# GpSimd joins the partial sums of a convolution chunk during the next chunk

## The chip, the cores and the metric

The kernel runs on the 8 cores of one Trainium2 chip. Each core computes 128 of the 1024 tokens from its own slice of the inputs; the cores don't exchange anything. The metric is the device time in microseconds (us) of the slowest core, the median of several executions.

## The reference

A decoder trunk of two layers over 1024 tokens of width 1024, in float32: an attention layer and then a convolution layer. The part that matters here is the convolution branch of the second layer:

```
proj = h @ w_in.astype(h.dtype)
a, b, z = jnp.split(proj, 3, axis=-1)
u = a * jax.nn.sigmoid(b)
u = lax.conv_general_dilated(
    u, dw_w.astype(u.dtype)[:, None, :],
    window_strides=(1,), padding=((CONV_WIDTH - 1, 0),),
    dimension_numbers=('NWC', 'WIO', 'NWC'),
    feature_group_count=CONV_CH) + dw_b.astype(u.dtype)
u = jax.nn.silu(_layernorm(u, ln_g, ln_b))
return (u * jax.nn.silu(z)) @ w_out.astype(h.dtype)
```

The convolution is depthwise (each of the 1024 channels has its own 31 taps) and causal. Its output of a channel is the sum of 31 shifted copies of `u`, each scaled with a number of its own, and a bias. The layer norm behind it takes mean and variance over all 1024 channels of a token, so nothing behind the layer norm starts before the last channel is convolved.

## The kernel before, in words

The channels lie on the 128 partitions and the tokens along a row. 1024 channels make 8 chunks (`KC` = 8) of 128 partitions x 128 tokens (160 with the halo). The function `tail` writes one instruction list for each engine; the lists run side by side and meet in semaphores. The order of the work is the order in which these lists are written out.

In the convolution stage the engines share a chunk c like this:

- TensorE multiplies the weights of `b` and `a` for chunk c. Its list is two to three chunks ahead of the convolution, behind a ring of four PSUM areas. Behind the products of chunk c (from c = 3 on) it adds the convolved chunk c - 3 to the sum of the mean (`add_mean`, L1431), for which it waits for the semaphore `s_cv`. Behind chunk 7 come the eight products for `z` (`conv_z`, L1393) with the last three additions to the mean among them: z0 to z3, mean of chunk 5, z4, mean of chunk 6, z5, mean of chunk 7, z6, variance, z7.
- ScalarE takes the sigmoid of `b` of chunk c + 1 (L1584) and then computes the first 13 taps of chunk c (10 for the last chunk), one instruction each (L1547). The first two taps are written to the two accumulators in SBUF, `acc`; the others go to a ring of four tiles `tap`. Ahead of the taps of the last chunk stand a table load (L1501) and the first two SiLUs of `z` (L1552). For a tap it waits until GpSimd has added the tap four places before it.
- GpSimd adds the taps of the ring to the two accumulators in turn (L1642, 11 a chunk, 8 for the last), and at the end of the chunk adds the second accumulator to the first (L1644).
- VectorE computes `u` of the chunk (`gated_input`, L1719) and the other 18 taps (21 for the last chunk), each as a fused multiply and add, L1742 and L1744 for the first two and L1747 for the rest, to two accumulators in PSUM, `dacc`, in turn. After a third of the taps of chunk c it joins the sums of chunk c - 1: `convolved` (L1725) adds a PSUM sum and GpSimd's sum to `cv`, and one tap later `joined` (L1730) adds the second PSUM sum to it and signals `s_cv`. The last chunk is joined right behind its own taps.

Accumulators and `u` exist twice, for even and odd chunks. ScalarE waits for `s_cv` of chunk c - 2 ahead of the taps of chunk c, since its accumulators must be free.

Of the kernel before, what the change touches and what calls it, by code (L numbers as in the profile page):

```python
# [23 lines left out]
ALU = mybir.AluOpType  # L24
# [3 lines left out]
P = 128  # L28
SEQ, DM = 1024, 1024
KC = DM // P  # L30
OWN = SEQ // NCORES
# [88 lines left out]
def wait(eng, sem, value):  # L120

    if value > 0:
        eng.wait_ge(sem, value)
# [1105 lines left out]
ND = [TAPS - n for n in NA]  # L1229
# [7 lines left out]
def tail(nc, a, keep):  # L1237
# [6 lines left out]
    with ExitStack() as ctx:  # L1244
        m = Memory(nc, ctx, "ta")
# [14 lines left out]
        acc = [[m.sb(f"acc{i}{j}", [P, OWN]) for j in range(2)] for i in range(2)]  # L1260
        tap = [m.sb(f"tap{i}", [P, OWN]) for i in range(4)]
        cv = m.sb("cv", [P, KC, OWN])
        cvsq = m.sb("cv_squares", [P, KC, OWN])
        result = m.sb("result", [P, KC, OWN])
        ring = [bank[:, half * HALF:(half + 1) * HALF] for bank in (keep.bank_s, keep.bank_t) for half in range(2)]
# [32 lines left out]
        s_padd = m.sem("tap_added")  # L1298
        s_dtap = m.sem("dve_tap_done")
        s_join = m.sem("first_taps_joined")  # L1300
        s_cv = m.sem("convolved")
# [46 lines left out]
        act_taps = [(c, n) for c in range(KC) for n in range(2, NA[c])]  # L1348
        tap_index = {tap_of: g for g, tap_of in enumerate(act_taps)}
        first_tap = [tap_index[c, 2] for c in range(KC)] + [len(act_taps)]  # L1350

        def tap_added(g):

            return g + 1 + act_taps[g][0]

        def chunk_added(c):

            return first_tap[c + 1] + c + 1

        def dve_taps(c):  # L1360

            return sum(ND[0:c + 1])
# [3 lines left out]
        with nc.Block() as block:  # L1366
            @block.sync
            def _(sp):
                sp.dma_start(pw1[:], a.pw1).then_inc(s_pw1, 16)
                sp.dma_start(p_in[1][:], a.p1).then_inc(s_pw1, 16)  # L1370
                for i in range(W_GATE[0] + KC - 2, W_GATE[0] + KC):
                    w.load(sp, i)
                for i in range(W_GATE[0] + KC, NBLK):
                    w.load(sp, i)
                for c in range(KC):
                    sp.wait_ge(s_x2[1], c + 1)
                    sp.dma_start(a.out[c * P:(c + 1) * P, :], result[:, c, :]).then_inc(s_out, 16)
                sp.wait_ge(s_out, 16 * KC)
# [238 lines left out]
            @block.gpsimd  # L1617
            def _(pool):
                def post_norm(l):
                    n = N[l]  # L1620
                    pool.wait_ge(s_rstd[l], 1)
                    pool.wait_ge(s_x, 16)
                    pool.wait_ge(s_yact[l], KC - DVE_NORM)
                    if l == 1:
                        pool.wait_ge(s_x2[0], KC)
                    for c in range(DVE_NORM, KC):
                        pool.tensor_tensor(y[:, c, 0:n], y[:, c, 0:n], rstd[:, 0:n], ALU.mult).then_inc(s_pnormed[l], 1)
                        pool.wait_ge(s_pnormed[l], c - DVE_NORM + 1)
                        pool.tensor_tensor(x[:, c, 0:n], x[:, c, 0:n] if l == 0 else x2[:, c, HALO:NQ], y[:, c, 0:n], ALU.add).then_inc(s_px1[l], 1)

                pool.memset(warm[:], 1.0).then_inc(s_warm0, 1)  # L1631
                post_norm(0)
                for c in range(KC):

                    sums = acc[c % 2]
                    pool.wait_ge(s_acc0, 2 * (c + 1))
                    for n in range(2, NA[c]):
                        g = tap_index[c, n]
                        pool.wait_ge(s_atap, g + 1)
                        if n >= 4:  # L1640
                            pool.wait_ge(s_padd, tap_added(g - 2))
                        pool.tensor_tensor(sums[n % 2][:], sums[n % 2][:], tap[g % len(tap)][:], ALU.add).then_inc(s_padd, 1)  # L1642
                    pool.wait_ge(s_padd, chunk_added(c) - 1)
                    pool.tensor_tensor(sums[0][:], sums[0][:], sums[1][:], ALU.add).then_inc(s_padd, 1)  # L1644
                post_norm(1)

            @block.vector
            def _(dve):
# [61 lines left out]
                def gated_input(c):  # L1710

                    q = c % 2
                    dve.wait_ge(*product("a", 1, c))
                    dve.wait_ge(s_csig, c + 1)
                    if c >= 2:
                        dve.wait_ge(s_atap, first_tap[c - 1])
                    if c == 0:
                        dve.wait_ge(s_scaled, 2)
                    dve.tensor_tensor(u[q][:], u[0][:] if c == 0 else bank("a", 1, c)[:, 0:NQ], sig[q][:], ALU.mult).then_inc(s_u, 1)  # L1719

                def convolved(c):

                    dve.wait_ge(s_dtap, dve_taps(c))
                    dve.wait_ge(s_padd, chunk_added(c))
                    dve.tensor_tensor(cv[:, c, :], dacc[c % 2][0], acc[c % 2][0][:], ALU.add).then_inc(s_join, 1)  # L1725

                def joined(c):

                    dve.wait_ge(s_join, c + 1)
                    dve.tensor_tensor(cv[:, c, :], cv[:, c, :], dacc[c % 2][1], ALU.add).then_inc(s_cv, 1)  # L1730

                gated_input(0)
                for c in range(KC):
                    q = c % 2
                    dve.wait_ge(s_u, c + 1)
                    if c == 0:
                        dve.wait_ge(s_std[0], 1)
                    for n, k in enumerate(range(NA[c], TAPS)):
                        dst, src, wk = dacc[q][n % 2], u[q][:, 2 + k:2 + k + OWN], chan[:, DWW + k, c:c + 1]
                        if n == 0:  # L1740
                            wait(dve, s_cv, c - 1)
                            dve.tensor_scalar(dst, src, wk, chan[:, DWB, c:c + 1], ALU.mult, ALU.add).then_inc(s_dtap, 1)  # L1742
                        elif n == 1:
                            dve.tensor_scalar(dst, src, wk, None, ALU.mult).then_inc(s_dtap, 1)  # L1744
                        else:
                            dve.wait_ge(s_dtap, dve_taps(c - 1) + n - 1)
                            dve.scalar_tensor_tensor(dst, src, wk, dst, ALU.mult, ALU.add).then_inc(s_dtap, 1)  # L1747
                        if n == ND[c] // 3 and c >= 1:
                            convolved(c - 1)
                        if n == ND[c] // 3 + 1 and c >= 1:  # L1750
                            joined(c - 1)
                    if c + 1 < KC:
                        gated_input(c + 1)
                convolved(KC - 1)
                joined(KC - 1)

                dve.wait_ge(s_mean, KC)
# [173 lines left out]
```

## Time and profile before

| | |
|---|---|
| median of the 3 runs shown | 616.55 us (615.25, 616.55, 692.71) |
| profiled execution | 615.8 us |
| its span, slowest core (core 7) | 614.0 us |
| spans of the 8 cores | 607.7 to 614.0 us |
| busy over the span: TensorE, VectorE, ScalarE, GpSimd | 594.5, 380.3, 267.6, 197.9 us |
| convolution stage on core 7 | 521.3 us (first `u`) to 567.4 us (last join) |

All times of the profile are counted from the start of core 7's span. The last 1.8 us of the execution (615.8 against 614.0) lie around the span. The busy sums are averages over stages with different limits: what counts for a change in the convolution stage is which engine is late in that stage.

### The profile page before, as it was taken

The numbers are of one execution on the slowest core, as the hardware profiler recorded it, in microseconds if no ns is written. First come the engines' busy times: TensorE is split into PE (matmuls) and PEld (weight loads), VectorE is DVE, ScalarE is ACT, GpSimd is POOL, SyncE is SP. The second block draws the span as 40 slices with busy tenths as digits, with TensorE's granted clock in tenths as the row PEclk, the third lists the DMA queues.
The fourth block names the chain that finished last, engine by engine and source line by source line (L and its number), as shares of the span: only waits on it lengthen the run. The fifth ranks groups of instructions, "written<-read, shape, count | busy, mean of one in ns | idle before, by whom it ended". The sixth has DMA issues, their size and how long they took to land. (4 is left out here: it accounts for less than half of the span.)

```text
span 614.0 us, 12573 instructions; the slowest of 8 cores (607.7 to 614.0 us)
## 1 busy us (share of the span) xinstructions
PE 594.5 (97%) x4786; PEld 555.5 (90%) x4786; DVE 380.3 (62%) x955; ACT 267.6 (44%) x689; POOL 197.9 (32%) x219
## 2 busy tenths in 40 slices
PE   8999999999999999999999999999999799998988
PEld 6699899899899899999999999998889798987887
DVE  4768693694694595496397387454552424999432
ACT  5743144243244335326316306257550444888531
POOL 4238234325326317316315325000000100898010
PEclk9999999999999999999999999999999999999999
DMA  8956027008008007107206305364679746776661
GB/s 250 310 170 177 7 69 206 2 31 244 2 6 240 31 1 235 41 1 213 65 0 181 96 0 145 98 180 136 204 207 297 266 139 200 223 222 190 191 212 35
DMA packets 24876, 84.75 MB, mean 138 GB/s; under 512 B 3056, under 2 KB 4848, under 8 KB 24688
## 3 DMA queue, kind: packets, MB, share of 16 engines
q1 hardware_dynamic: 24816, 83.94, 45.9%
q8 instruction: 39, 0.64, 0.4%
q14 instruction: 21, 0.17, 0.1%
HBM read 83.41 MB, written 0.52 MB: 137 GB/s over the span
## 5 line engine op out<-in xcount | busy, mean ns | idle before, releaser
L148 PE MATMUL all_bank_p<-layer_h_hi,all_w_hi 128*128 128x336 f32 (+2 forms) x488 | 167.4, 343 | 1.0 <-DVE layer_h_lo L1127 0.9
L150 PE MATMUL all_bank_p<-layer_h_hi,all_w_lo 128*128 128x336 f32 (+2 forms) x488 | 161.2, 330 | 0.0
L149 PE MATMUL all_bank_p<-layer_h_lo,all_w_hi 128*128 128x336 f32 (+2 forms) x488 | 161.1, 330 | 0.0
L196 POOL TENSOR_TENSOR all_w_lo<-all_w_raw,all_w_hi 128x1024 fp32r<-128x1024 f32 x38 | 90.5, 2382 | 130.3 <-ACT all_w_hi L190 130.3
L148 PEld LDWEIGHTS all_bank_p<-layer_h_hi,all_w_hi 128*128 128x128 f32 x488 | 91.6, 188 | 10.3 <-issue 4.5
L150 PEld LDWEIGHTS all_bank_p<-layer_h_hi,all_w_lo 128*128 128x128 f32 x488 | 91.6, 188 | 5.7
L149 PEld LDWEIGHTS all_bank_p<-layer_h_lo,all_w_hi 128*128 128x128 f32 x488 | 91.7, 188 | 4.8
L830 ACT ACTIVATE at_x_or_values_and_prob<-at_x_or_values_and_prob,at_bias 128x520 f32<-128x520 f32 x32 | 23.4, 730 | 132.8 <-DVE at_bias L1083 132.8
L1018 DVE TENSOR_TENSOR at_rope_parts_or_mixed<-all_bank_p,all_sin 64x160 f32<-64x160 f32 (+3 forms) x120 | 70.2, 585 | 1.6
L959 POOL TENSOR_TENSOR at_keys<-at_rope_parts_or_mixed 128x512 f32<-128x512 f32 (+1 forms) x32 | 34.7, 1094 | 72.7 <-DVE at_rope_parts_or_mixed L1018 72.7
L1015 DVE TENSOR_TENSOR at_rope_parts_or_mixed<-all_bank_p,all_cos 128x512 f32<-128x512 f32 (+2 forms) x38 | 27.9, 735 | 44.3 <-PE all_bank_p L150 38.6
L520 PE MATMUL all_bank_p<-all_h_queries,all_w_raw 128*128 128x160 f32 x352 | 50.5, 300 | 0.0
L520 PEld LDWEIGHTS all_bank_p<-all_h_queries,all_w_raw 128*128 128x128 f32 x352 | 48.3, 190 | 0.0
L1642 POOL TENSOR_TENSOR ta_acc<-ta_acc,ta_tap 128x128 f32<-128x128 f32 x85 | 35.5, 456 | 38.1 <-ACT ta_tap L1547 38.0
L842 ACT ACTIVATE at_x_or_values_and_prob<-all_bank_t,at_rstd_of_keys 128x80 f32<-128x80 f32 (+1 forms) x128 | 30.9, 323 | 36.1 <-PE all_bank_t L570 35.8
L190 ACT ACTIVATE all_w_hi<-all_w_raw 128x1024 fp32r<-128x1024 f32 x40 | 42.1, 1053 | 2.9 <-DMA all_w_raw<-w 2.4
L1747 DVE SCALAR_TENSOR_TENSOR all_bank_o<-ta_u,all_chan,all_bank_o 128x128 f32<-128x128 f32 x131 | 35.8, 347 | 0.0
L850 ACT ACTIVATE at_deep_prob<-all_bank_t,at_rstd_of_keys 64x20 f32<-64x20 f32 x128 | 34.9, 272 | 1.2
L1631 POOL MEMSET ta_warm<- 128x1 f32 x1 | 0.1, 98 | 96.9 <-POOLq L448 96.9
L1547 ACT ACTIVATE ta_tap<-ta_u,all_chan 128x128 f32<-128x128 f32 x85 | 30.0, 394 | 0.7 <-POOL ta_acc L1642 0.3
L1090 DVE TENSOR_SCALAR at_x_or_values_and_prob<-at_x_or_values_and_prob,at_den 128x456 f32<-128x456 f32 x32 | 27.7, 866 | 1.1
L825 ACT ACTIVATE at_v_turned_in<-at_v_turned_in 128x64 f32<-128x64 f32 x16 | 4.1, 257 | 54.5 <-PE all_bank_p L150 30.4
(270 smaller groups left out, 1079.8 us busy)
## 6 DMA issues: line engine op xcount, KB each, us to landing
all_w_raw<-w SPq DMA_DIRECT2D x136, 512.0 KB, 5.1
all_w_raw<-xt SPq DMA_DIRECT2D x8, 512.0 KB, 3.5
at_x_or_values_and_prob<-xk SPq DMA_DIRECT2D x5, 512.0 KB, 8.3
ta_pp_weights<-pw SPq DMA_DIRECT2D x1, 1024.0 KB, 5.1
all_h_queries<-xq SPq DMA_DIRECT2D x1, 640.0 KB, 10.7
all_cos<-xk SPq DMA_DIRECT2D x1, 512.0 KB, 13.3
all_sin<-xk SPq DMA_DIRECT2D x1, 512.0 KB, 13.9
at_deep_prob<-xk SPq DMA_DIRECT2D x1, 512.0 KB, 15.1
```

Source lines behind the costliest of these rows:

```text
L148: pe.matmul(out, lhs[0], rhs[0], start=first, stop=False)
L149: pe.matmul(out, lhs[0], rhs[1], start=False, stop=False)
L150: return pe.matmul(out, lhs[1], rhs[0], start=False, stop=last)
L190: act.activation(self.hi[n % NW][:], self.raw[SPLIT[n] % NRAW][:], ACT.Copy).then_inc(self.s_hi, 1)
L196: eng.tensor_tensor(self.lo[n % NW][:], self.raw[SPLIT[n] % NRAW][:], f(self.hi[n % NW][:]), ALU.subtract).then_inc(self.s_lo, 1)
L520: last = pe.matmul(out[:, 0:NQ], w.whole(i, k), keep.hq[:, k, :], start=k == 0, stop=k == KC - 1)
L842: act.activation(probT[0:rows, s % 2, i * NROW:(i + 1) * NROW], bank_t[0:rows, at + i * NROW:at + (i + 1) * NROW], ACT.Copy, scale=rcol[0: ...
L850: last = act.activation(to, source, ACT.Copy, scale=rcol[rows, r:r + 1])
L959: pool.tensor_tensor(keys[g][:, to], cos_part, sin_part, ALU.add).then_inc(s_rot, 1)
L1018: last = dve.tensor_tensor(by_sub_residue(sin_part[there, 0:n], c), by_age(src[here, 0:n], c), sin[here], ALU.mult)
L1642: pool.tensor_tensor(sums[n % 2][:], sums[n % 2][:], tap[g % len(tap)][:], ALU.add).then_inc(s_padd, 1)
L1747: dve.scalar_tensor_tensor(dst, src, wk, dst, ALU.mult, ALU.add).then_inc(s_dtap, 1)
```

## The change

For every chunk but the last, VectorE no longer joins sums. Its last tap but one reads its PSUM accumulator as before but writes to `cv` in SBUF, and its last tap writes to a new SBUF tile `second_sum` (two of them, for even and odd chunks), since GpSimd doesn't read PSUM. GpSimd then adds three tiles to `cv` of chunk c - 1 (both of its own accumulators and `second_sum`), ahead of its taps 4, 6 and 8 of chunk c, and signals `s_cv` with the third. Its merge of its two accumulators (L1644) stays for the last chunk alone, which VectorE joins as before. VectorE's last tap of chunk c now waits for `s_cv` of chunk c - 2.

```diff
+        second = [m.sb(f"second_sum{i}", [P, OWN]) for i in range(2)]
...
+                def join(c, part):
+                    if part == 0:
+                        pool.wait_ge(s_dtap, dve_taps(c))
+                        pool.wait_ge(s_padd, chunk_added(c))
+                    else:
+                        pool.wait_ge(s_join, 2 * c + part)
+                    other = (*acc[c % 2], second[c % 2])[part]
+                    pool.tensor_tensor(cv[:, c, :], cv[:, c, :], other[:], ALU.add).then_inc(s_join if part < 2 else s_cv, 1)
...
                     for n in range(2, NA[c]):
+                        if c >= 1 and n % 2 == 0 and 4 <= n <= 8:
+                            join(c - 1, n // 2 - 2)
...
-                    pool.wait_ge(s_padd, chunk_added(c) - 1)
-                    pool.tensor_tensor(sums[0][:], sums[0][:], sums[1][:], ALU.add).then_inc(s_padd, 1)
+                pool.wait_ge(s_padd, chunk_added(KC - 1) - 1)
+                pool.tensor_tensor(sums[0][:], sums[0][:], sums[1][:], ALU.add).then_inc(s_padd, 1)
...
+                        to = dst
+                        if c < KC - 1 and n == ND[c] - 2:
+                            to = cv[:, c, :]
+                        if c < KC - 1 and n == ND[c] - 1:
+                            wait(dve, s_cv, c - 1)
+                            to = second[q][:]
...
-                            dve.scalar_tensor_tensor(dst, src, wk, dst, ALU.mult, ALU.add).then_inc(s_dtap, 1)
-                        if n == ND[c] // 3 and c >= 1:
-                            convolved(c - 1)
-                        if n == ND[c] // 3 + 1 and c >= 1:
-                            joined(c - 1)
+                            dve.scalar_tensor_tensor(to, src, wk, dst, ALU.mult, ALU.add).then_inc(s_dtap, 1)
```

What stands on GpSimd before, for the first two chunks (`ta_acc` are its accumulators, `ta_tap` the ring):

```order
L1642 TENSOR_TENSOR ta_acc<-ta_acc,ta_tap 128x128 x11
L1644 TENSOR_TENSOR ta_acc<-ta_acc 128x128
L1642 TENSOR_TENSOR ta_acc<-ta_acc,ta_tap 128x128 x11
L1644 TENSOR_TENSOR ta_acc<-ta_acc 128x128
```

And on GpSimd now, chunk 0, chunk 1 and the first two adds of chunk 2:

```order
L1658 TENSOR_TENSOR ta_acc<-ta_acc,ta_tap 128x128 x13
L1645 TENSOR_TENSOR ta_cv<-ta_cv,ta_acc 128x128
L1658 TENSOR_TENSOR ta_acc<-ta_acc,ta_tap 128x128 x2
L1645 TENSOR_TENSOR ta_cv<-ta_cv,ta_acc 128x128
L1658 TENSOR_TENSOR ta_acc<-ta_acc,ta_tap 128x128 x2
L1645 TENSOR_TENSOR ta_cv<-ta_cv,ta_second_sum 128x128
L1658 TENSOR_TENSOR ta_acc<-ta_acc,ta_tap 128x128 x7
```

A middle chunk had 12 adds on GpSimd and has 14 now; the third join stands behind six taps and two joins of its chunk.

VectorE before, chunk 1 from its first tap to the next `u` (`all_bank_o` holds the PSUM accumulators):

```order
L1742 TENSOR_SCALAR all_bank_o<-ta_u,all_chan 128x128
L1744 TENSOR_SCALAR all_bank_o<-ta_u,all_chan 128x128
L1747 SCALAR_TENSOR_TENSOR all_bank_o<-ta_u,all_chan,all_bank_o 128x128 x5
L1725 TENSOR_TENSOR ta_cv<-all_bank_o,ta_acc 128x128
L1747 SCALAR_TENSOR_TENSOR all_bank_o<-ta_u,all_chan,all_bank_o 128x128
L1730 TENSOR_TENSOR ta_cv<-ta_cv,all_bank_o 128x128
L1747 SCALAR_TENSOR_TENSOR all_bank_o<-ta_u,all_chan,all_bank_o 128x128 x10
L1719 TENSOR_TENSOR ta_u<-all_bank_s,ta_conv_sigmoid 128x160
```

And now:

```order
L1763 TENSOR_SCALAR all_bank_o<-ta_u,all_chan 128x128
L1765 TENSOR_SCALAR all_bank_o<-ta_u,all_chan 128x128
L1768 SCALAR_TENSOR_TENSOR all_bank_o<-ta_u,all_chan,all_bank_o 128x128 x14
L1768 SCALAR_TENSOR_TENSOR ta_cv<-ta_u,all_chan,all_bank_o 128x128
L1768 SCALAR_TENSOR_TENSOR ta_second_sum<-ta_u,all_chan,all_bank_o 128x128
L1735 TENSOR_TENSOR ta_u<-all_bank_s,ta_conv_sigmoid 128x160
```

The two joins are gone from VectorE's chunk, and its last two taps write to SBUF. The lists of TensorE, ScalarE and the DMA queue hold the same instructions in the same order as before.

## Rows read from the trace of the kernel before

**Rows 1.** Page of the profile, core 7: span, and granted clock of TensorE in 40 slices.

```profile
span 614.0 us, 12573 instructions; the slowest of 8 cores (607.7 to 614.0 us)
PEclk9999999999999999999999999999999999999999
```

**Rows 2.** Chain of waits in order of time: start, us on the chain, what.

```profile
540.59 0.35 DVE all_bank_o L1747
540.93 0.19 DVE ta_cv L1725
541.13 0.26 DVE all_bank_o L1747
541.39 0.19 DVE ta_cv L1730
541.58 2.17 DVE all_bank_o L1747 x9
```

**Rows 3.** Timeline, VectorE: start, us, engine, line, operation, output<-inputs, form, [idle before <-releaser].

```profile
519.56 1.85 DVE L1699 SCALAR_TENSOR_TENSOR ta_y<-ta_x,all_chan,ta_rstd 128x160 f32<-128x160 f32 x6
...
529.93 0.29 DVE L1725 TENSOR_TENSOR ta_cv<-all_bank_o,ta_acc 128x128 f32<-128x128 f32 x1 [1.23 <-POOL ta_acc L1644]
...
538.63 0.31 DVE L1719 TENSOR_TENSOR ta_u<-all_bank_t,ta_conv_sigmoid 128x160 f32<-128x160 f32 x1
...
541.50 2.67 DVE L1747 SCALAR_TENSOR_TENSOR all_bank_o<-ta_u,all_chan,all_bank_o 128x128 f32<-128x128 f32 x10
544.08 0.31 DVE L1719 TENSOR_TENSOR ta_u<-all_bank_s,ta_conv_sigmoid 128x160 f32<-128x160 f32 x1
...
566.80 0.29 DVE L1725 TENSOR_TENSOR ta_cv<-all_bank_o,ta_acc 128x128 f32<-128x128 f32 x1
```

**Rows 4.** Timeline, GpSimd, chunks 0, 1, 4 and 7.

```profile
524.70 4.59 POOL L1642 TENSOR_TENSOR ta_acc<-ta_acc,ta_tap 128x128 f32<-128x128 f32 x11 [35.95 <-ACT ta_tap L1547]
529.37 0.46 POOL L1644 TENSOR_TENSOR ta_acc<-ta_acc 128x128 f32<-128x128 f32 x1
529.78 4.59 POOL L1642 TENSOR_TENSOR ta_acc<-ta_acc,ta_tap 128x128 f32<-128x128 f32 x11
...
545.56 4.58 POOL L1642 TENSOR_TENSOR ta_acc<-ta_acc,ta_tap 128x128 f32<-128x128 f32 x11 [0.33 <-ACT ta_tap L1547]
...
562.70 3.35 POOL L1642 TENSOR_TENSOR ta_acc<-ta_acc,ta_tap 128x128 f32<-128x128 f32 x8 [1.05 <-ACT ta_tap L1547]
```

**Rows 5.** Timeline, ScalarE, in chunks 1, 4 and 6 and at the end of the stage.

```profile
527.98 0.28 ACT L1584 ACTIVATE ta_conv_sigmoid<-all_bank_s 128x160 f32<-128x160 f32 x1
528.16 0.68 ACT L1547 ACTIVATE ta_acc<-ta_u,all_chan 128x128 f32<-128x128 f32 x2
528.75 1.26 ACT L1547 ACTIVATE ta_tap<-ta_u,all_chan 128x128 f32<-128x128 f32 x4
530.28 2.88 ACT L1547 ACTIVATE ta_tap<-ta_u,all_chan 128x128 f32<-128x128 f32 x7 [0.26 <-POOL ta_acc L1642]
...
544.43 0.69 ACT L1547 ACTIVATE ta_acc<-ta_u,all_chan 128x128 f32<-128x128 f32 x2 [0.76 <-DVE ta_u L1719]
545.03 3.90 ACT L1547 ACTIVATE ta_tap<-ta_u,all_chan 128x128 f32<-128x128 f32 x11
...
555.94 3.90 ACT L1547 ACTIVATE ta_tap<-ta_u,all_chan 128x128 f32<-128x128 f32 x11
...
566.99 0.28 ACT L1552 ACTIVATE ta_silu_z<-all_bank_s 128x128 f32<-128x128 f32 x1 [1.66 <-PE all_bank_s L1393]
...
568.72 1.23 ACT L1596 ACTIVATE ta_cv_squares<-ta_cv 128x512 f32<-128x512 f32 x2
```

**Rows 6.** Timeline, TensorE, of the same stage.

```profile
532.37 4.51 PE L1393 MATMUL all_bank_s<-ta_y,all_w_raw 128*128 128x160 f32 x32
...
560.91 2.02 PE L1393 MATMUL all_bank_t<-ta_y,all_w_raw 128*128 128x128 f32 x16 [1.65 <-DVE ta_u L1719]
...
565.00 1.95 PE L1393 MATMUL all_bank_s<-ta_y,all_w_raw 128*128 128x128 f32 x16
567.47 0.49 PE L1431 MATMUL all_bank_p<-ta_cv,all_ones 128*128 128x128 f32 x2 [0.51 <-DVE ta_cv L1730]
567.79 1.95 PE L1393 MATMUL all_bank_t<-ta_y,all_w_raw 128*128 128x128 f32 x16
569.58 1.95 PE L1436 MATMUL all_bank_p<-ta_cv_squares,all_ones 128*128 128x128 f32 x16
```

**Rows 7.** Timeline, TensorE, first gate products: core 7, then core 0.

```profile
594.70 5.67 PE L1404 MATMUL all_bank_s<-all_h_queries,all_w_raw 128*128 128x128 f32 x32 [1.87 <-DVE all_h_queries L1670]
...
591.46 4.09 PE L1404 MATMUL all_bank_s<-all_h_queries,all_w_raw 128*128 128x128 f32 x32 [1.87 <-DVE all_h_queries L1670]
```

**Rows 8.** Stretch table of core 7: from:to, us, busy PE, PEld, DVE, ACT, POOL, granted clock, DMA share, GB/s.

```profile
597.00:598.00 1.00, 1.00 (x7) 1.00 (x6) 0.00 (x0) 0.00 (x0) 0.00 (x0) 0.50 0.00 0
```

More of the change, by code:

```diff
@@ L1352, in tap_added @@
         def tap_added(g):
-            return g + 1 + act_taps[g][0]
+            return g + 1
         def chunk_added(c):
-            return first_tap[c + 1] + c + 1
+            return first_tap[c + 1] + (1 if c == KC - 1 else 0)
         def dve_taps(c):
@@ L1727, in joined @@
                 def joined(c):
-                    dve.wait_ge(s_join, c + 1)
+                    dve.wait_ge(s_join, 2 * (KC - 1) + 1)
                     dve.tensor_tensor(cv[:, c, :], cv[:, c, :], dacc[c % 2][1], ALU.add).then_inc(s_cv, 1)
@@ L1739, in _ @@
                         dst, src, wk = dacc[q][n % 2], u[q][:, 2 + k:2 + k + OWN], chan[:, DWW + k, c:c + 1]
+                        to = dst
[4 more added lines that the diff above has]
+                            to = second[q][:]
                         if n == 0:
-                            wait(dve, s_cv, c - 1)
                             dve.tensor_scalar(dst, src, wk, chan[:, DWB, c:c + 1], ALU.mult, ALU.add).then_inc(s_dtap, 1)
```

## The prediction

> **What bounds the kernel now.** I read the page first: core 7 is the slowest, with a span of 614.0 us [rows 1]. Its engine totals say little about one stage, so next I followed the chain of waits through the convolution. From 540.6 us on it runs on VectorE, tap after tap, and the two joins stand on it with 0.19 us each [rows 2]. VectorE's timeline shows the period of a middle chunk, 544.08 - 538.63 = 5.45 us, with no idle time in it [rows 3]. So VectorE is the bound of the middle chunks, and what leaves its list there could shorten the stage. The question is how close the next engine is.
>
> That is GpSimd. Eleven of its adds take 4.58 us and the last of them 0.46, so one starts every (4.58 - 0.46)/10 = 0.412 us, in every chunk [rows 4]. This is the engine's own pace and not its supply: ScalarE delivers taps every (3.90 - 0.39)/10 = 0.35 us where nothing holds it, and it had to wait for GpSimd once the ring was full, 0.26 us at 530.28 [rows 5]. From the first add of chunk 0 to that of chunk 1 it takes 529.78 - 524.70 = 5.08 us with 12 adds; the merge starts 0.54 us behind the last tap, since it needs its result. Against VectorE's 5.45 us that leaves GpSimd 0.37 us a chunk, which the trace shows as 0.33 us of idle time [rows 4]. TensorE has more room: 4.51 us of products in a chunk [rows 6].
>
> **The change, part by part.**
>
> *VectorE.* Each of seven chunks loses two joins. A join takes 0.19 us of the chain [rows 2], so the period falls from 5.45 to about 5.06 us. Writing the last two taps to SBUF costs nothing that I can find: the same operation between SBUF tiles, 160 wide, starts every (1.85 - 0.38)/5 = 0.29 us, and the 128 wide one on PSUM every 0.26 us, where 32 more elements explain the difference [rows 3]. VectorE also no longer waits 1.23 us for GpSimd's merge of chunk 0 [rows 3]. Alone, that is 7 x 0.39 + 1.23 = 4.0 us for VectorE.
>
> *GpSimd.* Each middle chunk loses the merge and gets three joins: 14 adds at 0.412 us make 5.77 us. That is above VectorE's new 5.06 us and even above the old period of 5.45 us, so GpSimd becomes the bound. All waits of the joins are met long before: each result that a join needs is at least three adds old, and VectorE is ahead.
>
> *ScalarE, between two chunks.* The ring holds four taps, so ScalarE can write the last tap of chunk c only when GpSimd has added tap 8, which is now its tenth add of the chunk: 9 x 0.412 + 0.46 = 4.17 us behind the chunk's start. From there: 0.04 us to ScalarE's restart (an add at 529.78 ended at 530.24, ScalarE went on at 530.28), 0.30 for the last tap, 0.18 for the sigmoid (527.98 to 528.16), and 545.56 - 544.43 = 1.13 us from the first tap of the next chunk to GpSimd's first add [rows 4, 5]. The sum is 5.82 us, just over the 5.77 of the adds. I take 5.82 us as the period.
>
> *Chunk 7.* Ahead of its taps ScalarE loads a table and does two SiLUs. Before, the last tap of chunk 6 started at 555.94 + 10 x 0.36 = 559.54, and GpSimd's first add of chunk 7 at 562.70, 3.16 us later [rows 4, 5]. This was partly covered by GpSimd's work; now it starts only 4.17 + 0.04 us into GpSimd's chunk 6, which gives 7.37 us from chunk 6 to chunk 7.
>
> *The sum.* GpSimd starts chunk 0 at 524.70 as before. Chunk 1 starts when ScalarE's first ring tap is there: 528.75 + 0.53 = 529.28. Chunk 6: 529.28 + 5 x 5.82 = 558.38. Chunk 7: 565.75, against 562.70 before. Its last tap is the eleventh add, at 565.75 + 10 x 0.412 = 569.87; the merge starts 0.54 later and lasts 0.46: 570.87. VectorE's join of chunk 7 follows 0.10 us behind (before, 529.83 to 529.93) at 570.97, against 566.80 [rows 3]: **4.2 us later**. VectorE had finished its taps by then; its gain of 4.0 us turns into waiting.
>
> *Behind it.* TensorE adds chunk 6 to the mean only after the third join, 8 x 0.412 + 0.46 = 3.76 us into chunk 7, at 569.5. Only then comes z5, before at 565.00 and now at 569.8, 4.8 us later. Its SiLU stands ahead of the table load and the squares on ScalarE, 3.72 us behind the start of z5 (565.00 to 568.72) [rows 5, 6], so they begin at 573.5, where the shift alone gives 572.9. The first square lasts 0.62 us; the variance, at 569.58 before, would start at 574.2 in place of 573.8: 0.4 us more.
>
> TensorE also idles longer. z4 waits for the SiLU of z0 (about 564.6) and ends at 566.4; then nothing until 569.5, a gap of 3.1 us. After a gap of 1.87 us the granted clock of core 7 fell to 0.50 of full speed, 1.2 of 2.4 GHz [rows 7, 8], and 32 products took 5.67 us where core 0, after the same gap and with the clock up, took 4.09: a price of 1.58 us. Shorter gaps of 1.65 us [rows 6] were followed by none. After 3.1 us I expect a fall on most cores, and z5, z6 and the variance behind it are on the path. The price lies between 0.4 us (no fall, the squares alone) and 1.6 us (a fall that lies wholly on this work; the squares are then hidden by it). Since a fall may begin or end beside the work, I take 1.0.
>
> Weight loads are issued as TensorE frees their buffers; they move back with it and stay ahead of it as now. Nothing else of the tail changes. Together 4.2 + 1.0 = **5.2 us** on the profiled execution's 615.8 us: **621.0 us**. That execution lies 0.75 us below the median of the runs shown, 616.55 us.
>
> **A rule against the trace.** GpSimd's pace decides: 14 adds fit into the 5.06 us that VectorE leaves only below 5.06/14 = 0.361 us each, and the rows say 0.412. The Trainium skill, page GPSIMD Engine Reference, section Elementwise — side-by-side cycle accounting, gives about 2.6 cycles of 1.2 GHz for each element of a two-input operation. An estimate by this page is 128 x 2.6/1.2 = 277 ns an add, 3.9 us for 14, and GpSimd would not be the bound; the measured pace is above it, and decides. [...]
>
> **Rivals.**
>
> 1. *The change pays: GpSimd keeps up.* If the pace between adds holds something that the joins don't have (taps from the fifth on wait for two semaphores), VectorE stays the bound. Its 4.0 us are then cut by TensorE, whose idle time up to 567.47 includes 1.65 and 0.51 us [rows 6] and about 1.1 us in smaller gaps: 3.3 us at most, so 612.5 us. It decides at 0.361 us an add. Against it: the first two taps, with one wait, and the add behind the merge (529.37 to 529.78, 0.41 us) have the same pace. The page's rate above belongs to this rival. Chance 0.05.
> 2. *GpSimd is the bound, but the clock stays up* in the new gap: 615.8 + 4.2 + 0.4 = 620.4 us, and if the slowest core is also spared its later fall [rows 7], 1.6 less, 618.8. Core 0 shows that a gap can pass without. Chance 0.27.
> 3. *It cancels out:* the joins cost GpSimd less than a full place each, some 0.39 us an add, 5.45 us a chunk: 615 to 617.5 us. Against it again the even pace. Chance 0.05.
> 4. *More falls of the clock.* TensorE now also waits for the mean of nearly every chunk, 5.82 - 4.51 - 0.22 = 1.1 us each. Such gaps left the clock up until now, and TensorE's lead pays for one fall. With one more fall on the path it is 622.5 to 624.5 us. Chance 0.09.
>
> **How the numbers follow.** The forecast, GpSimd as the bound with one fall of the clock, has 0.54: 621.0 us, on its own 619.5 to 622.8 (0.4 to 1.6 us for the term behind, and the 0.75 us to the median). The range, 617.8 to 624.0 us, takes in rival 2, with the 0.5 us by which runs lie below the profiled one, and most of rival 4. Faster or slower by over 2% means 12 us, about what a measurement of this kernel tells from no change; no case comes near it, since the stage's largest gain is 3.3 us and its largest loss about 8. So faster 0.01, within 2% 0.97, slower 0.02.
>
> **What would show it.** In the profile after: GpSimd without idle time from 529.3 us on, 14 adds a chunk in some 5.8 us, chunk 7 starting near 565.8; VectorE idle before its last tap or before `u`, waiting for GpSimd or ScalarE, and more than 3 us before its join of chunk 7; TensorE waiting for the third join in each chunk, and a gap near 3 us between z4 and the mean of chunk 6, with a granted clock of 0.5 behind it. Wrong it would be if joins start less than 0.38 us apart from their neighbours, if VectorE shows no idle time in chunks 2 to 6, or if its taps to SBUF take longer than 0.35 us.

## The result

The changed kernel is slower: 623.04 us in the median (619.2 to 623.8, 9 runs) against 615.1 us for the kernel before (10 runs); ratio 1.0113, 95% interval 1.0089 to 1.0136, or 7.0 us. On another chip the same pair gave 621.24 against 615.88 us, ratio 1.0077 (1.0055 to 1.0099), or 4.7 us. Medians are those of all runs of a kernel, ratios and intervals those of its fast runs (in a slow run the cores of a die show a lower granted clock), so a ratio is not the quotient of the two medians beside it: here these lie 7.9 and 5.4 us apart. The forecast was 5.2 us more, 621.0 us, within a range of 617.8 to 624.0; both medians lie in the range, and both ratios within 2%. The profiled execution took 620.6 us, with core 5 as its slowest; the median of the first chip lies 2.4 us above it.

The page of the changed kernel, the lines that answer to [rows 1], with the chain's shares of the span behind them; the last line is that of the kernel before:

```profile
span 618.8 us, 12572 instructions; the slowest of 8 cores (614.3 to 618.8 us)
...
PEclk9999999999999999999999999999999899999999
...
PE 12%; issue 4%; POOL 3%; ACT 1%; DMA 1%; DVE 1%; SPq 0%; POOLq 0%; ACTq 0%
...
PE 11%; DVE 5%; issue 2%; DMA 2%; ACT 1%; POOL 1%; SPq 0%; POOLq 0%; DVEq 0%; ACTq 0%
```

The chain that ended last had 5% of VectorE and 1% of GpSimd before; now it has 1% and 3%. The bound has moved. GpSimd's timeline of the changed kernel, core 5, in the columns of [rows 4]: chunk 0, chunk 1 and the start of chunk 2, then chunk 7.

```profile
524.54 4.59 POOL L1658 TENSOR_TENSOR ta_acc<-ta_acc,ta_tap 128x128 f32<-128x128 f32 x11 [34.81 <-ACT ta_tap L1550]
529.41 0.87 POOL L1658 TENSOR_TENSOR ta_acc<-ta_acc,ta_tap 128x128 f32<-128x128 f32 x2 [0.28 <-ACT ta_tap L1550]
530.24 0.45 POOL L1645 TENSOR_TENSOR ta_cv<-ta_cv,ta_acc 128x128 f32<-128x128 f32 x1
530.65 0.87 POOL L1658 TENSOR_TENSOR ta_acc<-ta_acc,ta_tap 128x128 f32<-128x128 f32 x2
...
532.71 0.45 POOL L1645 TENSOR_TENSOR ta_cv<-ta_cv,ta_second_sum 128x128 f32<-128x128 f32 x1
...
536.04 0.46 POOL L1645 TENSOR_TENSOR ta_cv<-ta_cv,ta_acc 128x128 f32<-128x128 f32 x1
...
565.92 0.87 POOL L1658 TENSOR_TENSOR ta_acc<-ta_acc,ta_tap 128x128 f32<-128x128 f32 x2 [1.64 <-ACT ta_tap L1550]
...
570.56 0.45 POOL L1660 TENSOR_TENSOR ta_acc<-ta_acc 128x128 f32<-128x128 f32 x1
```

A join takes one place like any add: 530.24 to 530.65 is 0.41 us, and nothing waits around it. The first joins within chunks 1 and 2 start at 530.24 and 536.04: a period of 5.80 us, where [rows 3] had 5.45. VectorE in the same trace, from the last taps of chunk 6 to the join of chunk 7:

```profile
556.54 0.33 DVE L1768 SCALAR_TENSOR_TENSOR ta_second_sum<-ta_u,all_chan,all_bank_o 128x128 f32<-128x128 f32 x1
557.53 0.32 DVE L1735 TENSOR_TENSOR ta_u<-all_bank_t,ta_conv_sigmoid 128x160 f32<-128x160 f32 x1 [0.66 <-ACT ta_conv_sigmoid L1587]
...
571.12 0.29 DVE L1741 TENSOR_TENSOR ta_cv<-all_bank_o,ta_acc 128x128 f32<-128x128 f32 x1 [7.66 <-POOL ta_acc L1660]
573.69 1.29 DVE L1777 SCALAR_TENSOR_TENSOR ta_cv<-all_bank_p,ta_cv 128x512 f32<-128x512 f32 x2 [1.96 <-PE all_bank_p L1434]
```

VectorE waits 7.66 us for GpSimd's last merge, where it waited for nobody in the row of 566.80 [rows 3]. TensorE, core 5, against [rows 6]:

```profile
533.22 0.49 PE L1434 MATMUL all_bank_p<-ta_cv,all_ones 128*128 128x128 f32 x2 [1.07 <-POOL ta_cv L1645]
...
564.88 2.02 PE L1396 MATMUL all_bank_s<-ta_y,all_w_raw 128*128 128x128 f32 x16 [0.57 <-ACT ta_silu_z L1555]
569.72 0.80 PE L1434 MATMUL all_bank_p<-ta_cv,all_ones 128*128 128x128 f32 x2 [2.81 <-POOL ta_cv L1645]
570.31 3.12 PE L1396 MATMUL all_bank_s<-ta_y,all_w_raw 128*128 128x128 f32 x16
...
573.49 1.95 PE L1396 MATMUL all_bank_t<-ta_y,all_w_raw 128*128 128x128 f32 x16
575.83 2.05 PE L1439 MATMUL all_bank_p<-ta_cv_squares,all_ones 128*128 128x128 f32 x16 [0.39 <-ACT ta_cv_squares L1599]
...
581.09 1.13 PE L1407 MATMUL all_bank_s<-ta_cv,all_w_raw 128*128 128x128 f32 x8 [1.42 <-DVE ta_cv L1787]
```

The additions to the mean of chunks 0 to 4 now wait for GpSimd's third join, some 1.0 us each, and so does that of chunk 6. There the wait of 2.81 us is followed by z5 in 3.12 us, where it took 1.95. The granted clock of that stretch, core 5, columns as in [rows 8], is 0.50, the lower of its two levels (1.2 of 2.4 GHz):

```profile
570.00:571.00 1.00, 1.00 (x6) 1.00 (x7) 0.00 (x0) 0.00 (x0) 0.92 (x3) 0.50 0.11 45
```

On core 0 of the same trace the clock stayed up after the same gap, and z5 took 1.95 us:

```profile
567.79 0.49 PE L1434 MATMUL all_bank_p<-ta_cv,all_ones 128*128 128x128 f32 x2 [2.81 <-POOL ta_cv L1645]
568.11 1.95 PE L1396 MATMUL all_bank_s<-ta_y,all_w_raw 128*128 128x128 f32 x16
```

The cores enter the stage up to 5 us apart, so a table by distance from GpSimd's first add of the stage is the fair comparison (us, from the timelines; "fall" is a stretch of granted clock at 0.50):

| | start of chunk 7 on GpSimd | VectorE's join of chunk 7 | first output product | first gate product | end |
|---|---|---|---|---|---|
| before, core 7 (fall at the gates) | 38.00 | 42.10 | 50.03 | 70.00 | 89.30 |
| before, core 0 (no fall) | 38.01 | 42.10 | 50.04 | 70.01 | 87.75 |
| changed, core 5 (fall at z5) | 41.38 | 46.58 | 56.55 | 76.52 | 94.26 |
| changed, core 0 (no fall there) | 41.47 | 46.68 | 55.20 | 75.18 | 92.88 |
| changed, core 1 (falls at z5 and the gates) | 41.40 | 46.60 | 56.10 | 76.08 | 95.41 |

Core 5 loses 4.48 us up to the join and 2.04 us from there to the first output product. At the gate products it gets 1.6 us back against core 7 of before, which fell there. Seven of the eight cores fell in the new gap, all but core 0. On all eight the granted clock read 1.00 from 519 to 564 us, so the waits of 1.0 us earlier in the stage brought no fall.

### The profile page after: what moved, and what is told of

It reads as the page before. It is cut to its first block and busy times, and to the rows that moved or that the text cites. A ratio compares the mean times of both kernels' runs of the same rounds, so it can differ in the third digit from the quotient of the medians.

```text
span 618.8 us, 12572 instructions; the slowest of 8 cores (614.3 to 618.8 us)
## 1 busy us (share of the span) xinstructions
PE 594.8 (96%) x4786; PEld 555.8 (90%) x4786; DVE 377.5 (61%) x941; ACT 266.7 (43%) x689; POOL 203.8 (33%) x233
## 5 line engine op out<-in xcount | busy, mean ns | idle before, releaser
L190 ACT ACTIVATE all_w_hi<-all_w_raw 128x1024 fp32r<-128x1024 f32 x40 | 42.1, 1053 | 2.5 <-DMA all_w_raw<-w 2.0
L1768 DVE SCALAR_TENSOR_TENSOR all_bank_o<-ta_u,all_chan,all_bank_o 128x128 f32<-128x128 f32 x117 | 30.9, 348 | 0.0
```

What stands on the lines that cost most here:

```text
L190: act.activation(self.hi[n % NW][:], self.raw[SPLIT[n] % NRAW][:], ACT.Copy).then_inc(self.s_hi, 1)
L1768: dve.scalar_tensor_tensor(to, src, wk, dst, ALU.mult, ALU.add).then_inc(s_dtap, 1)
```

## Experiments

All ratios are to the kernel before, run on the same chip. The theory: GpSimd's pace of one add every 0.41 us, with 14 adds a chunk, sets the stage, and behind it come the delay of z5 and the clock. Rivals: the waits of the joins, VectorE's writes to SBUF, or TensorE's wait for the mean.

**One tap fewer for GpSimd.**

```diff
-NA = [13] * (KC - 1) + [10]
+NA = [12] * (KC - 1) + [10]
```

> The changed kernel with 12 instead of 13 taps of chunks 0 to 6 on ScalarE and GpSimd, so 13 adds a chunk on GpSimd and 19 taps on VectorE. Theory (GpSimd's pace of 0.412 us an add sets the stage): the period between GpSimd's first adds falls from 5.82 to 13 x 0.412 = 5.36 us, chunk 7 starts at about 38 us behind GpSimd's first add instead of 41.4, VectorE's join of chunk 7 at 43 us instead of 46.6 (before the change: 42.1). A gap of 3 us on TensorE ahead of the mean of chunk 6 stays. Total 616.5 to 618.5 us where before is 615.1. Rival (the cost lies in the joins' waits or in VectorE's writes to SBUF): the period stays near 5.8 us, and the total at 621 to 623 us.

Measured: 619.99 against 618.9 us, ratio 1.0011 (0.9995 to 1.0028). GpSimd's timeline, core 7:

```profile
532.49 0.47 POOL L1645 TENSOR_TENSOR ta_cv<-ta_cv,ta_acc 128x128 f32<-128x128 f32 x1
...
537.85 0.47 POOL L1645 TENSOR_TENSOR ta_cv<-ta_cv,ta_acc 128x128 f32<-128x128 f32 x1
```

The period is 5.36 us. Chunk 7 starts at 37.7 us behind the first add and VectorE joins at 42.9, on all eight cores within 0.1 us. The joins and their waits are all still there, yet the loss up to the join shrinks from 4.5 to 0.8 us: the number of adds decides. Two parts of the expectation missed. The times were those of the first chip, on which it meant 1.4 to 3.4 us more than before; the ratio means 0.7 us (1.7 at the most). And no core had the gap of 3 us ahead of the mean of chunk 6: it was 0 to 1.6 us, since TensorE was late on this chip, whose granted clock read 0.81 over much of the stage (last section).

**VectorE's sums in SBUF, joined by VectorE.** The kernel before with one part of the change.

```diff
+                        to = dst
+                        if c < KC - 1 and n == ND[c] - 2:
+                            to = cv[:, c, :]
+                        if c < KC - 1 and n == ND[c] - 1:
+                            wait(dve, s_cv, c - 1)
+                            to = second[q][:]
...
-                            dve.scalar_tensor_tensor(dst, src, wk, dst, ALU.mult, ALU.add).then_inc(s_dtap, 1)
+                            dve.scalar_tensor_tensor(to, src, wk, dst, ALU.mult, ALU.add).then_inc(s_dtap, 1)
```

`convolved` then adds GpSimd's sum to `cv`, and `joined` adds `second`.

> The kernel before with one part of the change alone: VectorE's last two taps of chunks 0 to 6 go to cv and to a second sum in SBUF, and VectorE itself joins them at the old places. Theory (the place of the sums costs nothing): taps to SBUF start 0.26 us behind each other, joins last 0.28 us, the period stays 5.45 us, total as before, 615 +- 1 us. Rival (the Trainium skill, SBUF — State Buffer, Who interferes with whom: a VectorE instruction with two SBUF inputs contends with GpSimd's reads): the joins, which now read two SBUF tiles, are held up by GpSimd's adds of 0.46 us, up to 0.2 us each on average, 14 of them: up to 3 us more, and the adds of GpSimd near them get longer.

Measured: 618.75 against 618.9 us, ratio 1.0006 (0.9993 to 1.0019). The first row is VectorE's first join of a chunk on core 7 (count, then ns min/median/max, then first and last start); the next two are groups of that core's stage (busy us, mean ns), these joins and VectorE's last taps:

```profile
L1726 DVE TENSOR_TENSOR ta_cv<-ta_cv,ta_acc x7: 284/285/473, 533.0 to 566.3; 128x128 f32<-128x128 f32 x7
...
L1726 DVE TENSOR_TENSOR ta_cv<-ta_cv,ta_acc 128x128 f32<-128x128 f32 x7 | 2.5, 355 | 1.2 <-POOL ta_acc L1645 1.2
...
L1754 DVE SCALAR_TENSOR_TENSOR ta_second_sum<-ta_u,all_chan,all_bank_o 128x128 f32<-128x128 f32 x7 | 2.4, 337 | 0.0
```

Taps to SBUF take 337 ns, no longer than those to PSUM (347). The first joins, which now read two SBUF tiles, take 285 ns in the median but up to 473, 355 in the mean where the kernel before had 284: 0.5 us over seven of them. The second joins take 286 ns as before (279). VectorE's join of chunk 7 comes at 42.7 us in place of 42.1. The rule of the Trainium skill in SBUF — State Buffer, Who interferes with whom, is that a VectorE instruction with two SBUF inputs contends with a GpSimd instruction that reads SBUF. The trace agrees in size with some 0.5 us over the stage; that the long joins are such meetings isn't shown, and the ratio can't tell the sum from nothing. In the changed kernel VectorE has no such instruction: its two joins of the last chunk read PSUM and one SBUF tile.

**One join on GpSimd in place of three.** The adds of GpSimd's own sums to `cv` of chunks 0 to 6 are left out, so the result lacks them. VectorE's wait ahead of its last join then counts one signal in place of fifteen.

```diff
-                    if part == 0:
-                        pool.wait_ge(s_dtap, dve_taps(c))
-                        pool.wait_ge(s_padd, chunk_added(c))
-                    else:
-                        pool.wait_ge(s_join, 2 * c + part)
+                    if part < 2:
+                        return
+                    pool.wait_ge(s_dtap, dve_taps(c))
+                    pool.wait_ge(s_padd, chunk_added(c))
```

> The changed kernel with one join a chunk on GpSimd in place of three; left out are the adds of GpSimd's own two sums to cv of chunks 0 to 6. GpSimd has 12 adds a chunk as before the change. Theory (three joins are too many for GpSimd's pace, and VectorE without joins would be faster): the period is 5.0 to 5.1 us, VectorE's or GpSimd's; chunk 7 starts about 36 us behind GpSimd's first add, and VectorE's join of chunk 7 comes at 40.5 us (before: 42.1). What is gained is 1.3 to 1.7 us and not 4, since ScalarE's table load ahead of chunk 7 and GpSimd's own chain end it; the gap of TensorE ahead of the mean of chunk 6 is near 2.5 us and may cost up to 1.5 us of it. Total 613.5 to 615.5 us. Rival (joins as such, or the later signal to TensorE, cost what the change loses): total stays above 618 us.

Measured: 619.25 against 618.9 us, ratio 1.0005 (0.9991 to 1.0018). GpSimd and VectorE on core 7:

```profile
534.28 0.46 POOL L1644 TENSOR_TENSOR ta_cv<-ta_cv,ta_second_sum 128x128 f32<-128x128 f32 x1
...
539.27 0.47 POOL L1644 TENSOR_TENSOR ta_cv<-ta_cv,ta_second_sum 128x128 f32<-128x128 f32 x1
```

```profile
567.78 0.29 DVE L1740 TENSOR_TENSOR ta_cv<-all_bank_o,ta_acc 128x128 f32<-128x128 f32 x1 [2.86 <-POOL ta_acc L1659]
```

The period is 4.99 us, chunk 7 starts at 36.5 us and VectorE joins at 40.85 us, 1.25 us before the kernel before: the mechanism as expected. The gain in the total, expected at up to 1.6 us, didn't come. From the join to the first output product it took 8.7 to 10.9 us on the eight cores, and not by idle time: with the granted clock at 0.81 in this stage on this chip, TensorE itself was late. So the same kernel was run once more, on another chip.

> One join on GpSimd in place of three once more (the adds of GpSimd's own sums to cv of chunks 0 to 6 left out), on another chip: the first time TensorE's granted clock read 0.81 in this stage, and TensorE, not VectorE, was late. If the clock is at 1.00, TensorE waits for the mean of chunk 6 at most 2.5 us. Theory: the join of chunk 7 again 1.2 us earlier than before the change; from there to the first output product 8.5 us without a fall of the clock and up to 10 with one; ratio to before 0.998 to 1.002. Rival (the freed VectorE gives the whole 1.2 us or more to the end): ratio 0.998 or less on every core without a fall, the way behind the join 7.93 us.

Measured: 616.91 against 618.36 us in the medians, ratio 1.001 (0.9987 to 1.0033). The clock was at 1.00 through the stage. TensorE on core 0:

```profile
561.57 0.49 PE L1435 MATMUL all_bank_p<-ta_cv,all_ones 128*128 128x128 f32 x2 [1.97 <-POOL ta_cv L1645]
561.90 2.62 PE L1397 MATMUL all_bank_s<-ta_y,all_w_raw 128*128 128x128 f32 x16
```

The join came at 40.85 us again. Behind it four cores without a fall needed 8.52 to 8.54 us, so their output products start at 49.4, 0.65 us before the 50.04 of the kernel before; the four that fell behind the idle time of 1.97 us (z5 in 2.62 to 3.37 us) start them at 50.4 to 50.8, later than before. The slowest core of a run decides, and no gain can be measured. So freeing GpSimd of the surplus adds was not enough while TensorE's list waits for a later join and ScalarE's table load for z5.

**The gap filled.** Ten products that nobody reads between z4 and the mean of chunk 6.

```diff
                 conv_z(4)
+                for i in range(10):
+                    pe.matmul(bank_var[:, OWN:2 * OWN], keep.ones[:], keep.ones[:], start=True, stop=True)
                 add_mean(KC - 2)
```

> The changed kernel with ten extra products (128 x 128, on an unused part of a PSUM bank, read by nobody) on TensorE between z4 and the mean of chunk 6, 2.2 us at full clock, where TensorE is idle for 2.8 us. Theory (the idle gap lets the clock fall and this costs 0.9 to 1.6 us on 7 of 8 cores): the granted clock stays at 1.00 up to the first gate products on nearly every core, the way from VectorE's join of chunk 7 to the first output product is about 8.5 us on all cores (core 5 of the changed kernel: 9.97, core 0 without a fall: 8.52), total 1 to 2 us below the changed kernel's 623.0: 621 to 622 us. Rival (the fall has to do with the power of the chip or with the phase of the stage and not with this gap): as many cores fall as before, total unchanged or later by up to 0.5 us.

Measured: 623.82 against 618.9 us, ratio 1.0088 (1.0063 to 1.0113, 4 runs). TensorE on core 3:

```profile
568.38 2.40 PE L1476 MATMUL all_bank_p<-all_ones 128*128 128x128 f32 x20
571.11 0.49 PE L1434 MATMUL all_bank_p<-ta_cv,all_ones 128*128 128x128 f32 x2 [0.34 <-POOL ta_cv L1647]
571.44 1.95 PE L1396 MATMUL all_bank_s<-ta_y,all_w_raw 128*128 128x128 f32 x16
```

z5 takes 1.95 us again, and from the join to the first output product it is 8.52 to 8.54 us on all eight cores; in the changed kernel seven cores took 9.5 to 10.2. The idle gap is what brings the fall, and the price is 1.0 to 1.6 us on a core. In the total this hardly showed: three of the eight cores fell at the gate products (5.66 us and more in place of 4.09), where one did in the changed kernel and four in the kernel before, and the ratio lies between the two of the changed kernel. Once more, on another chip:

> The changed kernel with the gap ahead of the mean of chunk 6 filled by ten products, once more on another chip, beside the kernel before. Theory: no fall behind that gap on any core, first output product at 55.1 us behind GpSimd's first add on all eight; ratio 1.005 to 1.008, below the 1.0077 to 1.0113 of the unfilled one. Rival (falls at the gate products take the gain back): ratio 1.008 or more, with 4 or more of 8 cores at 5.5 us and more for the gate products.

Measured: 622.19 against 618.36 us in the medians, ratio 1.0074 (1.0043 to 1.0105). All eight cores reach the first output product at 55.1 to 55.2 us behind GpSimd's first add, none with a fall before it, and three fall at the gate products. That the ratio is below that of the unfilled kernel isn't shown, as the intervals overlap; that the fall belongs to the gap is.

**z5 ahead of the mean of chunk 6.**

```diff
                 conv_z(4)
-                add_mean(KC - 2)
                 conv_z(5)
+                add_mean(KC - 2)
                 add_mean(KC - 1)
```

> The changed kernel with z5 ahead of the mean of chunk 6 on TensorE; nothing else. Theory (0.6 us of the cost behind the join come from z5's SiLU, which holds up the table load and the squares): on a core without a fall of the clock the way from VectorE's join of chunk 7 to the first output product is 7.93 us, as before the change, in place of 8.52. The idle time of 2.8 us moves behind z5 and falls to about 1.2 us ahead of the mean of chunk 6 and 1.7 us ahead of that of chunk 7, so fewer cores fall. Total 0.6 to 1.5 us below the changed kernel: ratio to before 1.006 to 1.009. Rival (something else on ScalarE or VectorE makes the 0.6 us): 8.5 us on every core without a fall.

Measured: 621.42 against 615.75 us, ratio 1.0104 (1.0062 to 1.0147). Core 1, the one core without a fall on this stretch, needs 7.93 us from the join to the first output product: the 0.6 us were z5's, as far as one core shows it. The other half of the expectation failed. Seven of eight cores still fell, later than before. TensorE on core 0:

```profile
569.80 0.49 PE L1434 MATMUL all_bank_p<-ta_cv,all_ones 128*128 128x128 f32 x2 [1.03 <-POOL ta_cv L1645]
571.86 0.49 PE L1434 MATMUL all_bank_p<-ta_cv,all_ones 128*128 128x128 f32 x2 [1.58 <-DVE ta_cv L1746]
572.19 2.93 PE L1396 MATMUL all_bank_t<-ta_y,all_w_raw 128*128 128x128 f32 x16
574.91 2.64 PE L1439 MATMUL all_bank_p<-ta_cv_squares,all_ones 128*128 128x128 f32 x16
```

The idle time in two pieces, 1.03 and 1.58 us, was followed by a fall as that of 2.81 us was; now z6 and the variance pay for it, 9.55 us from join to output product on six cores and 10.85 on the seventh.

**The changed kernel again, and what can be had from the idea.** Four kernels on one chip: the changed kernel; the kernel before with its idle time at the gates filled by seven products; a balanced version of the change; and both together.

```diff
                 for c in range(PP1_EARLY + 1, KC):
                     embedding(1, c)
+                for i in range(7):
+                    pe.matmul(bank_var[:, OWN:2 * OWN], keep.ones[:], keep.ones[:], start=True, stop=True)
```

The balanced version, against the changed kernel:

```diff
-NA = [13] * (KC - 1) + [10]
+NA = [12] * (KC - 1) + [5]
...
-                        if c >= 1 and n % 2 == 0 and 4 <= n <= 8:
+                        if 1 <= c < KC - 1 and n % 2 == 0 and 4 <= n <= 8:
                             join(c - 1, n // 2 - 2)
+                        if c == KC - 1 and n >= 3:
+                            join(c - 1, n - 3)
...
+                join(KC - 2, 2)
                 pool.wait_ge(s_padd, chunk_added(KC - 1) - 1)
...
-                add_mean(KC - 2)
                 conv_z(5)
+                add_mean(KC - 2)
                 add_mean(KC - 1)
```

> The changed kernel itself, unchanged, on the same chip as the three kernels beside it. Expected: about 1.1% slower than before, as measured first (ratio 1.0113), with a fall of the granted clock in the gap of 2.8 us ahead of the mean of chunk 6 on most cores. If the excess of that first figure over the 5 to 6 us seen on one core came from the chip of that day, the ratio is nearer 1.009.

> The kernel before with seven extra products (read by nobody) on TensorE in its idle 1.87 us ahead of the second layer's gate products, 1.5 us of work. Theory (an idle gap on TensorE lets the clock fall on some cores, and the slowest core of a run is usually one of them): no fall in the gate products, which take 4.09 us on every core in place of 5.5 to 5.7 on half of them; the median of the slowest core falls by 0.5 to 1.6 us, ratio 0.9975 to 0.999. Rival (which core falls has to do with something else): 4 of 8 cores still fall, ratio 1.000.

> The changed kernel balanced by the pace measured: 12 taps of chunks 0 to 6 and 5 taps of chunk 7 on ScalarE and GpSimd, the other 26 of chunk 7 on VectorE, the joins of chunk 6 close behind each other, and z5 ahead of the mean of chunk 6 on TensorE. Theory: GpSimd starts chunk 7 at 37.7 us behind its first add, ends its chain at 40.7; VectorE computes u of chunk 7 at 34.2 and needs 7.1 us for 26 taps, so its join comes at 41.1 to 41.4 us (before: 42.1), and 8.0 us later the output products: 49.1 to 49.4 (before: 50.0). Ratio 0.998 to 0.9995, about 0.8 us faster, unless a fall of the clock in the remaining gap of 1.4 to 2 us takes it back. Rival (the join in the next chunk costs more than adds, for instance TensorE's wait for the mean): the output products come at 51 us or later, ratio above 1.002.

> f2 with the seven extra products of f1 ahead of the gate products. Theory: the two gains add, ratio 0.996 to 0.9985 to before, 1 to 2 us faster than both kernels. Rival: the clock falls elsewhere in place of the gate products, ratio as f2.

| kernel | median, us | ratio to before (615.88 us) |
|---|---|---|
| changed | 621.24 | 1.0077 (1.0055 to 1.0099) |
| before, gates filled | 615.33 | 0.9988 (0.9968 to 1.0009) |
| balanced | 615.39 | 0.9982 (0.9967 to 0.9997) |
| balanced, gates filled | 614.15 | 0.9976 (0.9962 to 0.9990) |

In the changed kernel five of eight cores fell behind the gap this time. With the gates filled, TensorE's idle time there is 0.31 us, and the gate products take 4.09 us on all eight cores; core 0:

```profile
597.02 1.73 PE L1489 MATMUL all_bank_p<-all_ones 128*128 128x128 f32 x14
599.06 4.09 PE L1404 MATMUL all_bank_s<-all_h_queries,all_w_raw 128*128 128x128 f32 x32 [0.31 <-DVE all_h_queries L1672]
```

Its ratio still can't be told from 1. Core 0 was the slowest there for another reason: its granted clock had read 0.83 from 480 to 500 us (core 1: 1.00), and it entered the stage at 529.0 us, the other seven at 521 to 525. The balanced version, core 3: the end of GpSimd's chain, VectorE's join, the variance.

```profile
567.17 0.44 POOL L1663 TENSOR_TENSOR ta_acc<-ta_acc 128x128 f32<-128x128 f32 x1
```

```profile
568.44 0.29 DVE L1744 TENSOR_TENSOR ta_cv<-all_bank_o,ta_acc 128x128 f32<-128x128 f32 x1
```

```profile
569.11 0.49 PE L1434 MATMUL all_bank_p<-ta_cv,all_ones 128*128 128x128 f32 x2 [0.97 <-DVE ta_cv L1749]
569.43 1.95 PE L1396 MATMUL all_bank_t<-ta_y,all_w_raw 128*128 128x128 f32 x16
571.22 1.95 PE L1439 MATMUL all_bank_p<-ta_cv_squares,all_ones 128*128 128x128 f32 x16
```

VectorE joins without waiting, at 41.4 us behind GpSimd's first add (42.1 before), and the first output product follows at 49.35 (50.04). This is 0.7 us on every core. With the gates filled the version is 1.5 us, 0.24%, below the kernel before, with the whole interval below 1; without them its interval just ends below 1. Against the kernel before with its gates filled the ratios can't tell a gain, as the intervals overlap, but the traces can: no core of either fell on this stretch, and each comes to its first output product and to its end 0.7 us earlier. The balanced version changes more than the joins, though. The kernel before with the new split of the last chunk, or with z5 moved, was not run, so how much of the 0.7 us belongs to the joins is open.

## Why the prediction was right, and where it missed

*GpSimd becomes the bound: right.* Forecast were 0.412 us an add and 5.82 us a chunk; measured 0.41 and 5.80 to 5.83. With 13 adds the period was 5.36, with 12 adds 4.99 us.

*The ring, ScalarE and chunk 7: right, short by 0.3 us.* Forecast were 41.05 us from GpSimd's first add to chunk 7, measured 41.4; and 46.3 us to VectorE's join, measured 46.6. Nearly all of it arises at chunk 1: the forecast let GpSimd go on 4.58 us after its first add, and it took 4.87, with 0.28 us of idle time on each of the eight cores (the row of 529.41). ScalarE was on time:

```profile
528.58 2.13 ACT L1550 ACTIVATE ta_tap<-ta_u,all_chan 128x128 f32<-128x128 f32 x6
```

From its first ring tap of chunk 1, 528.58, the forecast's 0.53 us lead to 529.11, and GpSimd started at 529.41. What held it there is open; it wasn't tried. The rest is a slip: the forecast put the last tap of chunk 6 at 555.94 + 10 x 0.36, where its own pace of 0.351 gives 559.45, and with it 7.46 us from chunk 6 to chunk 7 in place of 7.37. Measured were 7.45 to 7.47.

*VectorE: right.* Without joins its chunks took 5.06 us (531.29 to 536.35 between two `u`, as forecast), writing to SBUF cost nothing, and its gain turned into 7.66 us of waiting.

*Behind the join: the mechanisms right, the term too small.* Without a fall z5, the SiLU and the squares cost 0.6 us, where 0.4 was forecast (8.52 against 7.94 us on core 0 of both kernels). With a fall the whole term was 1.6 to 2.2 us on seven cores; the forecast capped it at 1.6 and took 1.0. The step that failed is "the squares are then hidden by it": the fall slows z5 itself, z5's SiLU holds up the table load and the squares, and in the row of 575.83 TensorE still waits 0.39 us for them with its clock up again. The two costs add up, on six of the seven cores. On core 1, where the fall lasted through z6 (2.70 us), the squares were hidden as forecast, and the term was 1.57 us.

*The sum, and the luck in it.* Core 5 came out 6.5 us later at the first output product than core 7 before, for 5.2 forecast, but then was spared the fall at the gates (1.6 us), so the profiled executions differ by 4.8 us. The forecast treated this fall as fixed. That the profiled 620.6 us lie so near 621.0 is two misses that nearly cancel.

The first chip's median is another matter: 623.04 us lie above the forecast's own 619.5 to 622.8, in the span of rival 4. The slowest core of both traces, core 7 before and core 5 of the changed kernel, had two falls over the whole span, one of them some 30 us ahead of the stage, where TensorE waits for a DMA (core 5 after, core 7 before):

```profile
492.00:494.00 2.00, 2.00 (x10) 2.00 (x9) 0.00 (x0) 1.41 (x3) 0.00 (x0) 0.50 0.02 6
...
490.00:492.00 2.00, 1.90 (x9) 1.93 (x10) 0.99 (x4) 0.28 (x1) 0.00 (x0) 0.50 0.06 23
```

A core with one fall has a mean granted clock of 0.997, one with two 0.994. In eight of ten executions of the changed kernel on the first chip the slowest core read 0.992 or 0.989, by this scale three or four falls; in the six on the second chip 0.992 to 0.997. So falls differ from core to core and from execution to execution, which is the likely reason for 7.0 us here and 4.7 there. It isn't shown, as these executions have no trace and the two intervals overlap.

*Rivals.* The first (the change pays, 612.5 us) was priced too high. With VectorE freed and GpSimd at 12 adds a chunk, the join came 1.25 us earlier, not 3.3 or 4, since ScalarE's table load ahead of chunk 7 and GpSimd's merge come next, and the output products 0.65 us earlier at best. Its threshold of 0.361 us an add was never near. The second, the clock staying up, is what one core of eight did in one trace of the changed kernel and three in the other, never the slowest. The third, that it cancels out, needed a period of 5.45 us and met 5.80 to 5.83. The fourth had the median of the first chip in its span, but not by its cause: TensorE's waits of 1.0 us for the mean in chunks 1 to 5 brought no fall.

*The page's rate.* The estimate from the Trainium skill, GPSIMD Engine Reference, section Elementwise — side-by-side cycle accounting, 277 ns an add, would have called the change a gain. The measured pace differs and decides: the runs with 12, 13 and 14 adds a chunk bear out 0.41 us.

## What to carry to other kernels

Before moving small operations to a second engine, count its instructions per period and multiply by its pace, start to start, not by the rate per element: here two adds more on GpSimd, 0.82 us, undid 0.39 us saved on VectorE. Then ask who waits for the result in its new place: TensorE stood behind a join that now came 3.8 us into the next chunk. And the split of the work must be moved along with the joins: with one tap a chunk given back, five of the last chunk's ten, and z5 moved ahead, the kernel was 0.7 us faster to the output products than the kernel before.

## What the runs showed of the hardware that was not expected

- TensorE's clock fell to 0.50 (1.2 of 2.4 GHz) after idle time of 1.87 us on some cores, after 1.97 to 1.99 us on 4 of 8, after 2.81 us on 12 of 16 core records, and after pieces of 1.03 and 1.58 us with two products between them on 7 of 8. Right behind the 1.42 and 1.65 us of the kernels before and after it didn't, but length alone doesn't settle it: core 1 fell at the gates after 1.61 us in the second experiment and after 1.62 us in the third (first run). Filling the gap ahead of the mean of chunk 6 with products that nobody reads kept the clock up there on all 16 core records, and filling that at the gates on all 16 of those.
- On the chip of the experiments with twelve taps, with VectorE's joins from SBUF, with one join (first run) and with the gap filled (first run), the granted clock also read 0.81 over long parts of the stage, on all cores and with all four kernels; the kernel before took 618.9 us there. Core 3 of the second experiment:

```profile
540.00:550.00 10.00, 10.00 (x64) 10.00 (x63) 9.96 (x40) 9.09 (x28) 9.34 (x23) 0.81 0.66 181
```

- A VectorE add of two SBUF tiles took 0.285 us in the median and 0.473 at worst in a stage in which GpSimd added as well.
